# A two-block sequence model on one core: query and key norms as token columns, one tile of depthwise taps on GpSimd, query tiles of heads t and t+4

## The chip, the cores and the metric

One NeuronCore of one Trainium2 chip runs the whole program; the other cores are idle. The metric is the device time of one execution in microseconds. The kernel before was timed three times: median 2538.36 us, from 2531.75 to 2540.13. A trace was taken of one further execution.

The engines are named as the profile names them: PE is TensorE (matmuls; PEld its weight loads), DVE is VectorE, ACT is ScalarE, POOL is GpSimd, SP issues the DMA transfers.

## The reference, cut to what matters

The model has two blocks of two layers each. The change lies in the second block, in its token mixer: for 256 latent and 256 context tokens the normalised input is projected to everything at once, and three branches are computed from it: a gated depthwise convolution of width 31, a two-way mLSTM, and attention with 8 query heads and 2 key heads of 64 channels, whose queries and keys are RMS-normalised per head and rotated.

```python
def token_mixers(hx, hc, cos, sin, want_ctx, w_in, ...):
    cu_x, mqkv_x, mo_x, mg_x, aq_x, ak_x, av_x, bg_x = jnp.split(hx @ w_in, offsets, axis=-1)
...
    conv_x = conformer_conv(cu_x, conv_dw_w, conv_dw_b, conv_ln_w, conv_ln_b, w_conv_out)
...
    k_x = apply_rope(attn_heads(ak_x, ATTN_KV_HEADS, k_norm_w), cos, sin)
    q_x = apply_rope(attn_heads(aq_x, ATTN_HEADS, q_norm_w), cos, sin).reshape(b, n, ATTN_KV_HEADS, ATTN_GROUP, ATTN_HEAD_DIM)
    attn_x = latent_attention(q_x, jnp.concatenate([k_c, k_x], axis=1), jnp.concatenate([v_c, v_x], axis=1)) @ w_attn_out

def conformer_conv(u, dw_w, dw_b, ln_w, ln_b, w_o):
    a, g = jnp.split(u, 2, axis=-1)
    h = dwconv(a * jax.nn.sigmoid(g), dw_w, dw_b)
    return jax.nn.silu(layernorm(h, ln_w, ln_b)) @ w_o
```

Query head h attends with key head h // 4. In the second layer only the latent tokens are wanted at the end, so most of its work is half as wide (256 columns instead of 512).

## The kernel before, in words

Activations lie transposed: channels on the 128 partitions, tokens along the free axis, 512 of them (256 context, then 256 latent). All five engines run one program each, written out by hand in one order for the whole model, and meet through semaphores: `when(name)` is the semaphore value at which a named step is done. Nothing is reordered, so an instruction that waits holds everything behind it on its engine.

**Weights** come through a ring of five slots of 1 MB (1024 rows by 256 columns); SP asks for a slot as soon as the one five places earlier has been used (L606 and the loader around it).

**Strips.** Most projections are computed to more than one part of precision: ScalarE rounds half a slot to `w_high` (L1343), DVE subtracts it from the raw weights to get the low half (`low_part`, L2158), the activations are split in the same way, and TensorE runs three groups of matmuls: high by high, low weights by high activations, high weights by low activations (`split_strip`). One such strip is 128 output channels, half a slot. All matmuls go through the helper at L668. There are three `w_high` buffers, so ScalarE works two strips ahead.

**The stage around the change** (`second_layer`, L973 on TensorE, around L1560 on ScalarE, L2221 on DVE) goes through 29 strips in this order: `cug` and `cua` (the two halves of the convolution's input, eight strips), `mg` (the mLSTM's gates, 16 columns), `mk` (mLSTM keys, eight strips, always 512 wide), `aq` (attention queries, four), `mq` (mLSTM queries, eight). In the second layer `aq` and `mq` are 256 wide.

- DVE forms the gated input `glup` of a convolution tile (`glu`, L2171), then works through the 4 x 31 depthwise taps, four or five after each low half (`taps`, L2175; each tap after the first is one multiply-add of 128x512, L2187). In the middle come the gate sums of the mLSTM (L2190 to L2212, twelve instructions). After the last strip it finishes the taps, copies the gate rows (`gate_rows`, L2214, waits for the last tap) and the gate columns (L2251).
- TensorE, after the last `mq` strip, transposes the gates (L1048), then waits for the squares of keys and queries, multiplies each by a block matrix of ones to have the sum over a head's 64 channels on every partition of that head (L1052 to L1058), projects the first four quarters of the mLSTM's values (`project_values`), rotates keys and queries by a matmul (L1062 to L1069), projects two more quarters, and copies each key head to both halves of the partitions (`kdup`, L1072). Then comes attention; the ten remaining value quarters stand between its steps (L1126).
- ScalarE squares keys and queries only after the gate columns are copied (L1615 to L1621), takes five roots of 128x512 (L1298), and later the exponentials of attention (L1645).
- DVE takes five reciprocals of 128x512 (L2258) and scales keys and queries (L2261), applies the rotation (L2266 to L2280), and in attention takes maxima (L2293, L2295) and scales the probabilities (L2304).
- GpSimd does one thing in this stage: after the last `mq` strip it adds the two parts of the activations together again into `hT` (`whole_again`, L1757, eight adds of 128x512 at L1761), which the value projections read.

## Time and profile before

| | |
|---|---|
| runs, median (lowest to highest) | 2538.36 us (2531.75 to 2540.13) |
| the profiled execution, its own time | 2541.06 us |
| its span, first to last instruction | 2538.9 us |
| mean granted TensorE clock | 0.974 of full speed |
| stage of the change, layer 0 | `cug` from about 745, last `mq` strip ends near 924.6, attention 963.6 to 1036.8 us |
| stage of the change, layer 1 | `cug` from about 1880, last `mq` strip ends near 2003.6, attention 2049.6 to 2107.7 us |

How to read it: times in the rows are microseconds from the start of the span. The trace is of one execution, 2.7 us above the median of the runs. "Busy" leaves out the time in which an engine's instruction waits for a semaphore, but not the time in which an instruction that has started is held up by something else: that shows as a longer instruction. What stands in brackets behind a line of a timeline is the idle time before it and who ended it. A number behind an x is the count of instructions merged into the line, and such a line's length runs from the start of the first to the end of the last.

### The profile page before, as it was taken

Reading aid. Unit: us, or ns where it says so; the run is one execution under the profiler, and the core shown is the slowest. Engines: PE = TensorE matmul, PEld = TensorE weight load, DVE = VectorE, ACT = ScalarE, POOL = GpSimd, SP = SyncE. Lnnn points to the kernel's source line nnn. Section 1 sums busy time; section 2 is a strip of 40 time slices with the busy share of each in tenths; the row PEclk is TensorE's granted clock in tenths of the full one; section 3 lists DMA queues with packets and bytes.
Section 4 is the critical chain, followed back from the end, with each engine's and each line's share of the span. In section 5 each row is a group of like instructions: output and inputs, shape, how many; then the busy total and the mean of one; then the engine's idle time right before and its main releaser. Section 6 shows DMA issues by size and latency. Waiting matters only on the chain.

```text
span 2538.9 us, 33028 instructions
## 1 busy us (share of the span) xinstructions
PE 2424.4 (95%) x13954; PEld 1946.6 (77%) x13954; DVE 1447.5 (57%) x2644; ACT 947.5 (37%) x1558; POOL 21.7 (1%) x23
## 2 busy tenths in 40 slices
PE   7999999999989999999999999999989799998999
PEld 5888888878857777655687768885867678898999
DVE  2565553655645984543434466665257945566985
ACT  3346533366433224324122243331234233444552
POOL 0000000000000010000000000000000100000000
PEclk9999899998989999999999999999989899999999
DMA  9788356875333221101232222232223311264553
GB/s 306 239 265 277 107 162 221 267 251 180 103 115 100 83 83 34 34 25 34 91 116 95 88 66 95 88 96 75 96 68 112 104 50 51 84 199 149 183 179 121
DMA packets 322915, 323.11 MB, mean 127 GB/s; under 512 B 11856, under 2 KB 322384, under 8 KB 322640
## 3 DMA queue, kind: packets, MB, share of 16 engines
q1 hardware_dynamic: 322768, 321.00, 39.6%
q8 instruction: 110, 1.80, 0.3%
q14 instruction: 37, 0.30, 0.0%
HBM read 319.93 MB, written 1.05 MB: 126 GB/s over the span
## 4 chain that ended last, share of the span: by engine, by line
PE 84%; DVE 10%; ACT 3%; DMA 2%; issue 1%; SPq 0%; ACTq 0%
PE ps L668 83%; DVE arena L2187 2%; DMA ring<-w_in 1%; DVE parts L2158 1%; DMA ring<-w_ada 1%; DVE parts L1827 1%; DVE arena L2258 1%; PE ps L1101 1%; ACT w_high L1343 0%; DVE arena L2135 0%; DVE arena L2204 0%; DVE parts L2152 0%; SPq L606 0%; DVE arena L1919 0%; DVE arena L1970 0%
## 5 line engine op out<-in xcount | busy, mean ns | idle before, releaser
L668 PE MATMUL ps<-parts,w_high 128*128 128x256 f32 (+1 forms) x5936 | 1054.5, 327 | 4.0 <-DVE parts L2152 2.4
L668 PEld LDWEIGHTS ps<-parts,w_high 128*128 128x128 f32 x5936 | 886.4, 191 | 128.4 <-issue 19.1
L668 PE MATMUL ps<-parts,parts 128*128 128x256 f32 (+1 forms) x2904 | 535.1, 326 | 17.0 <-DVE parts L2158 9.3
L1343 ACT ACTIVATE w_high<-ring 128x1024 fp32r<-128x1024 f32 (+1 forms) x382 | 388.1, 1024 | 397.1 <-PE ps L668 344.3
L668 PEld LDWEIGHTS ps<-parts,parts 128*128 128x128 f32 x2904 | 438.1, 191 | 70.3 <-DVE parts L2158 11.8
L2158 DVE TENSOR_TENSOR parts<-ring,w_high 128x1024 fp32r<-128x1024 f32 (+2 forms) x262 | 304.2, 1169 | 209.0 <-ACT w_high L1343 208.7
L668 PE MATMUL ps<-hT,ring 128*128 128x512 f32 (+2 forms) x640 | 199.9, 492 | 22.3 <-ACT hT L1551 22.3
L668 PE MATMUL ps<-ring,hT 128*128 128x256 f32 (+1 forms) x896 | 190.5, 372 | 4.0 <-ACT hT L1370 4.0
L668 PEld LDWEIGHTS ps<-hT,ring 128*128 128x128 f32 (+1 forms) x640 | 110.8, 184 | 104.1 <-issue 87.7
L668 PE MATMUL ps<-arena 128*64 128x256 f32 (+7 forms) x928 | 182.1, 395 | 7.5 <-ACT arena L1434 2.3
L668 PEld LDWEIGHTS ps<-ring,hT 128*128 128x128 f32 x896 | 162.2, 194 | 32.4 <-issue 12.1
L668 PEld LDWEIGHTS ps<-arena 128*128 128x128 f32 (+2 forms) x928 | 123.5, 170 | 61.2 <-issue 30.9
L1827 DVE TENSOR_TENSOR parts<-ring,w_high 128x1024 fp32r<-128x1024 f32 x88 | 105.0, 1221 | 104.9 <-ACT w_high L1343 104.9
L2187 DVE SCALAR_TENSOR_TENSOR arena<-arena,cols 128x512 f32<-128x512 f32 (+1 forms) x240 | 155.2, 647 | 7.0
L1742 ACT ACTIVATE arena<-ps 128x512 f32<-128x512 f32 (+1 forms) x88 | 43.2, 491 | 230.0 <-PE ps L668 230.0
L668 PE MATMUL ps<-arena,ring 128*128 128x512 f32 (+1 forms) x304 | 99.3, 485 | 0.0
L668 PE MATMUL ps<-ring,csel 128*32 128x256 f32 x1152 | 74.2, 399 | 17.5 <-DMA ring<-w_ada 15.1
L1707 ACT ACTIVATE arena<-ps,cols 128x512 f32<-128x512 f32 (+1 forms) x48 | 27.8, 581 | 168.1 <-PE ps L668 125.9
L668 PEld LDWEIGHTS ps<-arena,ring 128*128 128x128 f32 x304 | 57.5, 190 | 38.9 <-issue 34.9
L668 PE MATMUL ps<-arena,cst 128*128 128x512 f32 (+4 forms) x168 | 65.8, 533 | 19.5 <-ACT arena L1619 15.3
L668 PEld LDWEIGHTS ps<-ring,csel 128*32 128x32 f32 x1152 | 34.6, 113 | 48.0 <-issue 14.8
L2293 DVE TENSOR_REDUCE arena<-ps 128x1 f32<-128x512 f32 (+1 forms) x48 | 28.6, 597 | 66.5 <-PE ps L668 66.5
(251 smaller groups left out, 1873.0 us busy)
## 6 DMA issues: line engine op xcount, KB each, us to landing
ring<-w_in SPq DMA_DIRECT2D x122, 1024.0 KB, 5.3
ring<-ada_w SPq DMA_DIRECT2D x48, 1024.0 KB, 5.3
ring<-ffn_w_up SPq DMA_DIRECT2D x44, 1024.0 KB, 5.1
ring<-w_ada SPq DMA_DIRECT2D x24, 1024.0 KB, 7.5
ring<-w_out SPq DMA_DIRECT2D x16, 1024.0 KB, 5.1
ring<-ffn_w_down SPq DMA_DIRECT2D x16, 1024.0 KB, 5.1
ring<-w_out SPq DMA_DIRECT2D x16, 512.0 KB, 4.1
ring<-w_mlstm_out SPq DMA_DIRECT2D x8, 1024.0 KB, 5.1
```

Source lines behind the costliest of these rows:

```text
L668: return tensor.matmul(o, a, b, start=first, stop=last)
L1101: i = tensor.transpose(u[:, kb * P:(kb + 1) * P], att_p[:, n % 2, b, kb * P:(kb + 1) * P], ident)
L1343: scalar.activation(half_high(m), half_raw(m), ACT.Copy).then_inc(*a.step(("w_high", m)))
L1707: scalar.activation(sgt[:, n // 2 % 2, n % 2, lo:TT], bank(("bg", l, b, t))[:, lo:TT], ACT.Sigmoid, bias=col(g2, "branch_gate_b_2")[:, gat ...
L1742: scalar.activation(o, bank((name, l, t))[:, lo:TT].rearrange("p (a b) -> p a b", b=SEQ), ACT.Copy).then_inc(*a.step(("upad", l, s, part, ...
L1827: vector.tensor_tensor(half_low(n), half_raw(n), half_high(n).bitcast(F32), ALU.subtract).then_inc(*v.step(("w_low", n)))
L2158: vector.tensor_tensor(half_low(n), half_raw(n), half_high(n).bitcast(F32), ALU.subtract).then_inc(*v.step(("w_low", n)))
L2187: vector.scalar_tensor_tensor(out=o, in0=x, scalar=wk, in1=o, op0=ALU.mult, op1=ALU.add).then_inc(*v.step(("dw", l, t, k), *((("cacc", l, ...
L2258: vector.reciprocal(r, r).then_inc(*v.step(("hr", l, t)))
L2293: vector.tensor_reduce(a_nm[:, at:at + 1], bank(("atts", l, n, b))[:, 0:nk], AX_X, ALU.max, negate=True).then_inc(*v.step(("attx", l, n, b)))
```

## The change

- **Taps.** The last of the four convolution tiles (tile 3) goes to GpSimd: `pool_taps` does each tap as a tensor_scalar into a scratch tile (the last tile of `mq`, not yet used) and an add, each waiting for the one before. DVE keeps three tiles, four taps after each low half, and its last taps come after the rotation. ScalarE's copy of the last `mq` strip waits for tile 3. GpSimd rebuilds `hT` after the taps.
- **Norms.** The squares are taken by ScalarE right behind the query copies, into tiles that are free by then. Between the first and second `mq` slot TensorE multiplies each 128-token block of squares, as weights, by two columns of ones per head half: sums lie as columns, tokens on partitions (`qk_sums`). ScalarE takes the roots of 4 and 16 columns, DVE their reciprocals (after the low half n = 26), and after the second slot TensorE spreads each column over 64 partitions by a matmul with the identity (`qk_spread`). DVE scales keys and queries with it from PSUM. The rotation's matmuls follow the third slot (`qk_turn`). The factor 1/8 of the scores goes into the queries' norm, so the scaling of the maxima and of the exponent go.
- **Heads.** The columns of the query weights are fetched so that tile t holds heads t and t+4, and the rows of the attention output weights to match. The two heads of a tile then need key heads 0 and 1, which lie on the same partition halves, and the key copies (`kdup`) go.
- **Values.** All sixteen value quarters now stand in attention, from its third step on (`quarters`).

The diff, cut to its core:

```diff
+    def query_columns(l, s):
+
+        return [(KT, (2 * j + g) * A_DH, A_DH, rows(w["w_in_2"], l, 0, KT, AQ + (g * 4 + 2 * s + j) * A_DH, A_DH)) for j in range(2) for g in range(A_KV)]
+
+    def head_rows(l, s):
+
+        half = w["w_attn_out_2"].shape[1] // A_KV
+        return [(4, 0, 256, w["w_attn_out_2"][l, g * half:(g + 1) * half, s * 256:(s + 1) * 256].rearrange("(k p) n -> p k n", p=A_DH), 0, g * A_DH, (g + 1) * A_DH) for g in range(A_KV)]
...
+                if part == "aq":
+                    yield (part, l, s), query_columns(l, s)
+                else:
+                    yield whole((part, l, s), w["w_in_2"], l, off + s * 256)
...
+POOL_TILES = (3,)
...
-        rotq = Carve(pb_at)(4, SEQ)
+        rotq = Carve(EM_AT)(4, SEQ)
+        qk_r = kdup[:, 1, 0:40].rearrange("p (a b c) -> p a b c", a=5, b=4)
+
+        def qk_sq(t):
+
+            return (kdup[:, 0, :], em, dn, rr[:, 0, :], rr[:, 1, :])[t]
...
-                project("mq", 4, lo)
+
+                def qk_blocks(t):
+
+                    return range(lo // P if t else 0, 4)
+
+                def qk_sums():
+
+                    u = unit(("qksum", l))
+                    for t in range(5):
+                        pe.wait_ge(*when(("aqsq", l, t - 1) if t else ("aksq", l)))
+                        for b in qk_blocks(t):
+                            at = (4 * t + b) * 2
+                            i = mm(u[:, at:at + 2], qk_sq(t)[:, b * P:(b + 1) * P], const("blk")[:, 0:P:64])
+                    i.then_inc(*pe.step(("full", ("qksum", l))))
+
+                def qk_spread():
+
+                    pe.wait_ge(*when(("qk_r", l)))
+                    for t in range(5):
+                        u = unit(("qkb", l, t))
+                        for b in qk_blocks(t):
+                            for e in range(2):
+                                i = mm(u[e * 64:(e + 1) * 64, b * P:(b + 1) * P], qk_r[:, t, b, e:e + 1].to_broadcast([P, 64]), ident)
+                        i.then_inc(*pe.step(("full", ("qkb", l, t))))
+
+                def qk_turn():
+
+                    u = unit(("rk2", l))
+                    pe.wait_ge(*when(("aknorm", l)))
+                    mm(u[:, 0:SEQ], const("rotb"), ak[:, CTX:TT]).then_inc(*pe.step(("full", ("rk2", l))))
+                    for i2 in range(2):
+                        u = unit(("rq2", l, i2))
+                        pe.wait_ge(*when(("aqnorm", l, 2 * i2)))
+                        pe.wait_ge(*when(("aqnorm", l, 2 * i2 + 1)))
+                        mm(u, const("rotb"), aq[:, 2 * i2:2 * i2 + 2, CTX:TT]).then_inc(*pe.step(("full", ("rq2", l, i2))))
+
+                project_slot("mq", 0, lo)
+                qk_sums()
+                project_slot("mq", 1, lo)
+                qk_spread()
+                project_slot("mq", 2, lo)
+                qk_turn()
+                project_slot("mq", 3, lo)
...
-                u = unit(("kq", l))
-                pe.wait_ge(*when(("aksq", l)))
-                mm(u, const("blk"), sqt[:, 4, :]).then_inc(*pe.step(("full", ("kq", l))))
-                for t in range(4):
-                    u = unit(("qq", l, t))
-                    pe.wait_ge(*when(("aqsq", l, t)))
-                    mm(u[:, lo:TT], const("blk"), sqt[:, t, lo:TT]).then_inc(*pe.step(("full", ("qq", l, t))))
-                for quarter in range(4):
-                    project_values(quarter)
-
-                u = unit(("rk2", l))
-                pe.wait_ge(*when(("aknorm", l)))
-                mm(u[:, 0:SEQ], const("rotb"), ak[:, CTX:TT]).then_inc(*pe.step(("full", ("rk2", l))))
-                for i2 in range(2):
-                    u = unit(("rq2", l, i2))
-                    pe.wait_ge(*when(("aqnorm", l, 2 * i2)))
-                    pe.wait_ge(*when(("aqnorm", l, 2 * i2 + 1)))
-                    mm(u, const("rotb"), aq[:, 2 * i2:2 * i2 + 2, CTX:TT]).then_inc(*pe.step(("full", ("rq2", l, i2))))
-                for quarter in range(4, 6):
-                    project_values(quarter)
-                for g in range(A_KV):
-                    u = unit(("kdup", l, g))
-                    pe.wait_ge(*when(("akrope", l)))
-                    mm(u, const(f"dup{g}"), ak).then_inc(*pe.step(("full", ("kdup", l, g))))
...
-                    pe.wait_ge(*when(("kdup", l, h // 4)))
+                    pe.wait_ge(*when(("akrope", l)))
...
-                    for quarter in quarters(n, len(jobs)):
+                    todo = quarters(n, len(jobs))
+                    for quarter in todo[:1]:
                         project_values(quarter, VALUE_BANKS)
                     att_turn(n)
+                    for quarter in todo[1:2]:
+                        project_values(quarter, VALUE_BANKS)
                     if n % 2 == 0:
                         if n + 2 < len(jobs):
                             att_scores(n + 2)
                         if n:
                             att_values(n - 2)
+                    for quarter in todo[2:]:
+                        project_values(quarter, VALUE_BANKS)
...
+                a.wait_ge(*when(("aqraw", l, 3)))
+                a.wait_ge(*when(("glu", l, DW_T - 1)))
+                scalar.activation(qk_sq(0), ak, ACT.Square).then_inc(*a.step(("aksq", l)))
+                for t in range(4):
+                    scalar.activation(qk_sq(t + 1)[:, lo:TT], aq[:, t, lo:TT], ACT.Square).then_inc(*a.step(("aqsq", l, t)))
                 for t in range(KT):
                     high_parts(mix, half_no[("mq", l, t // 2), t % 2] + 2)
                     a.wait_ge(*when(full(("mq", l, t))))
+                    if t == KT - 1:
+                        a.wait_ge(*when(("cacc", l, DW_T - 1)))
                     scalar.activation(mq[:, t, lo:TT], bank(("mq", l, t))[:, lo:TT], ACT.Copy).then_inc(*a.step(("mq", l, t), read(("mq", l, t))))
+                    if t == 1:
+                        a.wait_ge(*when(full(("qksum", l))))
+                        u = bank(("qksum", l))[:, 0:40].rearrange("p (a b c) -> p a b c", a=5, b=4)
+                        scalar.activation(qk_r[:, 0], u[:, 0], ACT.Sqrt, scale=1.0 / A_DH, bias=eps).then_inc(*a.step())
+                        scalar.activation(qk_r[:, 1:5, lo // P:4], u[:, 1:5, lo // P:4], ACT.Sqrt, scale=1.0, bias=const("eps64")).then_inc(*a.step(("qk_root", l), read(("qksum", l))))
...
+            def pool_taps(l):
+
+                first = 1 if l == DEPTH - 1 else 0
+                turn = mq[:, KT - 1, first * SEQ:TT].rearrange("p (a b) -> p a b", b=SEQ)
+                for t in POOL_TILES:
+                    o = cacc[:, t, first * SEQ:TT].rearrange("p (a b) -> p a b", b=SEQ)
+                    p.wait_ge(*when(("glu", l, t)))
+                    for k in range(DW_K):
+                        wk = col(f"p2b_{l}", "conv_dw_w_2")[:, k * DW_T + t:k * DW_T + t + 1]
+                        x = glup[:, t, first:2, k:k + SEQ]
+                        if k == 0:
+                            gpsimd.tensor_scalar(o, x, wk, col(f"p2a_{l}", "conv_dw_b_2")[:, t:t + 1], ALU.mult, ALU.add).then_inc(*p.step(("dw", l, t, k)))
+                        else:
+                            p.wait_ge(*when(("dw", l, t, k - 1)))
+                            gpsimd.tensor_scalar(turn, x, wk, None, ALU.mult, ALU.bypass).then_inc(*p.step(("tap", l, t, k)))
+                            p.wait_ge(*when(("tap", l, t, k)))
+                            gpsimd.tensor_tensor(o, o, turn, ALU.add).then_inc(*p.step(("dw", l, t, k), *((("cacc", l, t),) if k == DW_K - 1 else ())))
...
-            whole_again(0)
-            whole_again(1)
+            for l in range(DEPTH):
+                pool_taps(l)
+                whole_again(l)
...
-                    for m in range(taps_done[0], min(taps_done[0] + n, DW_T * DW_K)):
+                    for m in range(taps_done[0], min(taps_done[0] + n, POOL_TILES[0] * DW_K)):
...
-                    v.wait_ge(*when(("cacc", l, DW_T - 1)))
+                    v.wait_ge(*when(("cacc", l, 1)))
...
-                    taps(5)
+                    taps(4)
                 gate_sums()
                 for n in range(16, 29):
                     low_part(mix_half + n)
-                    taps(5)
-                taps(DW_T * DW_K)
-                gate_rows()
-                v.wait_ge(*when(full(("mcol", l))))
-                v.wait_ge(*when(full(("mcol", l))))
-                vector.tensor_copy(m_cols, bank(("mcol", l))[:, 0:64].rearrange("p (a b c) -> p a b c", a=4, b=4)).then_inc(*v.step(("mcol", l), read(("mcol", l))))
-
-
+                    taps(4)
+                    if n == 26:
+                        v.wait_ge(*when(("qk_root", l)))
+                        vector.reciprocal(qk_r[:, 0], qk_r[:, 0]).then_inc(*v.step())
+                        vector.reciprocal(qk_r[:, 1:5, lo // P:4], qk_r[:, 1:5, lo // P:4]).then_inc(*v.step(("qk_r", l)))
                 for t in range(5):
+                    c0 = lo if t else 0
                     x = ak if t == 0 else aq[:, t - 1, lo:TT]
-                    r = rr[:, t % 2, (lo if t else 0):TT]
-                    v.wait_ge(*when(("hroot", l, t)))
-                    vector.reciprocal(r, r).then_inc(*v.step(("hr", l, t)))
-                    v.wait_ge(*when(("hr", l, t)))
+                    v.wait_ge(*when(full(("qkb", l, t))))
                     v.wait_ge(*when(("aksq", l) if t == 0 else ("aqsq", l, t - 1)))
-                    vector.scalar_tensor_tensor(out=x, in0=x, scalar=col(g2, "k_norm_w_2" if t == 0 else "q_norm_w_2"), in1=r, op0=ALU.mult, op1=ALU.mult).then_inc(*v.step(("hnorm", l, t), ("aknorm", l) if t == 0 else ("aqnorm", l, t - 1)))
+                    vector.scalar_tensor_tensor(out=x, in0=x, scalar=col(g2, "k_norm_w_2" if t == 0 else "q_norm_w_2"), in1=bank(("qkb", l, t))[:, c0:TT], op0=ALU.mult, op1=ALU.mult).then_inc(*v.step(("aknorm", l) if t == 0 else ("aqnorm", l, t - 1), read(("qkb", l, t))))
+                taps(10)
...
+                taps(DW_T * DW_K)
+                gate_rows()
+                v.wait_ge(*when(full(("mcol", l))))
+                vector.tensor_copy(m_cols, bank(("mcol", l))[:, 0:64].rearrange("p (a b c) -> p a b c", a=4, b=4)).then_inc(*v.step(("mcol", l), read(("mcol", l))))
...
-                        vector.tensor_reduce(a_nm[:, at:at + 1], bank(("atts", l, n, b))[:, 0:nk], AX_X, ALU.max, negate=True).then_inc(*v.step(("attx", l, n, b)))
-                        v.wait_ge(*when(("attx", l, n, b)))
-                        vector.tensor_scalar(a_nm[:, at:at + 1], a_nm[:, at:at + 1], A_DH ** -0.5, None, ALU.mult, ALU.bypass).then_inc(*v.step(("attm", l, n, b)))
+                        vector.tensor_reduce(a_nm[:, at:at + 1], bank(("atts", l, n, b))[:, 0:nk], AX_X, ALU.max, negate=True).then_inc(*v.step(("attm", l, n, b)))
...
-    return [q for q in range(6, 16) if (q - 6) // 2 * jobs // 5 + (q % 2 if jobs > 8 else 0) == n]
+    first = 2
+    at = lambda n: max(0, n - first) * 16 // (jobs - first)
+    return list(range(at(n), at(n + 1)))
```

## Rows read from the trace of the kernel before

**Rows 1.** The page: busy time of each engine, and the chain that ended last, by engine.

```profile
PE 2424.4 (95%) x13954; PEld 1946.6 (77%) x13954; DVE 1447.5 (57%) x2644; ACT 947.5 (37%) x1558; POOL 21.7 (1%) x23
...
PE 84%; DVE 10%; ACT 3%; DMA 2%; issue 1%; SPq 0%; ACTq 0%
```

**Rows 2.** View by windows: stretch, length, PE, PEld, DVE, ACT, POOL busy, clock, DMA.

```profile
850.00:925.00 75.00, 73.87 (x311) 59.26 (x312) 71.88 (x92) 17.01 (x23) 0.29 (x1) 0.96 0.27 84
...
1964.00:2003.50 39.50, 36.24 (x288) 34.59 (x286) 37.96 (x67) 14.28 (x22) 0.00 (x0) 1.00 0.51 160
```

**Rows 3.** View by lines, DVE, 797 to 925 us: busy, mean ns, idle before.

```profile
L2187 DVE SCALAR_TENSOR_TENSOR arena<-arena,cols 128x512 f32<-128x512 f32 x113 | 84.8, 751 | 3.3
L2158 DVE TENSOR_TENSOR parts<-ring,w_high 128x1024 fp32r<-128x1024 f32 x20 | 24.4, 1219 | 5.5 <-ACT w_high L1343 5.4
```

**Rows 4.** Timeline of DVE, layer 0: start, length, instructions.

```profile
797.46 0.69 DVE L2171 TENSOR_TENSOR arena<-ps,arena 128x512 f32<-128x512 f32 x1 [1.68 <-PE ps L668]
...
840.34 0.67 DVE L2194 SCALAR_TENSOR_TENSOR arena<-arena 4x512 f32<-4x512 f32 x1
```

**Rows 5.** Timeline of TensorE, layer 0; a wait ended before a line in brackets.

```profile
851.13 3.78 PE L668 MATMUL ps<-parts,parts 128*128 128x512 f32 x8 [3.42 <-DVE parts L2158]
...
864.84 2.03 PE L668 MATMUL ps<-parts,parts 128*128 128x512 f32 x8
...
920.74 2.03 PE L668 MATMUL ps<-parts,parts 128*128 128x512 f32 x8
```

**Rows 6.** Chain of waits, layer 1: a tap alone, and the first of eight slow.

```profile
2003.41 0.50 DVE arena L2187
...
2003.93 1.38 DVE arena L2187
```

**Rows 7.** Timeline of GpSimd: hT rebuilt in layer 0 and in layer 1.

```profile
924.71 9.84 POOL L1761 TENSOR_TENSOR hT<-parts,parts 128x512 f32<-128x512 f32 x8 [923.67 <-PE ps L668]
...
2003.73 11.10 POOL L1761 TENSOR_TENSOR hT<-parts,parts 128x512 f32<-128x512 f32 x8 [1068.99 <-PE ps L668]
```

**Rows 8.** Timeline of DVE, layer 1.

```profile
1908.48 0.43 DVE L2171 TENSOR_TENSOR arena<-ps,arena 128x256 f32<-128x256 f32 x1 [0.29 <-PE ps L668]
...
1936.73 1.23 DVE L2158 TENSOR_TENSOR parts<-ring,w_high 128x1024 fp32r<-128x1024 f32 x1 [11.62 <-ACT w_high L1343]
```

**Rows 9.** Timeline of TensorE, layer 1: strips, norms, first scores.

```profile
1960.07 2.03 PE L668 MATMUL ps<-parts,parts 128*128 128x512 f32 x8
...
1964.74 1.12 PE L668 MATMUL ps<-parts,parts 128*128 128x256 f32 x8
...
1967.61 1.12 PE L668 MATMUL ps<-parts,parts 128*128 128x256 f32 x8
...
2018.91 5.29 PE L668 MATMUL ps<-arena,cst 128*128 128x512 f32 x10 [14.19 <-ACT arena L1619]
...
2049.57 1.99 PE L668 MATMUL ps<-arena 64*128 64x512 f32 x8 [0.78 <-ACT arena L1631]
```

**Rows 10.** Timeline at the start of attention, layer 0.

```profile
963.63 1.13 PE L668 MATMUL ps<-arena 64*128 64x256 f32 x8 [0.78 <-ACT arena L1631]
...
964.69 3.72 PE L668 MATMUL ps<-ring,hT 128*128 128x256 f32 x16
...
968.25 0.60 PE L1101 MATMUL ps<-cst,arena 128*128 128x128 f32 x4
...
971.22 0.35 DVE L2304 TENSOR_SCALAR arena<-arena 128x256 f32<-128x256 f32 x1
```

**Rows 11.** Chain of waits: the pieces with which the mLSTM begins after attention.

```profile
1036.84 137.78 PE ps L668 x424
...
2107.74 72.68 PE ps L668 x336
```

**Rows 12.** Timeline of TensorE: full weights against three columns.

```profile
123.98 0.95 PE L668 MATMUL ps<-cst,ada_y 128*128 128x3 f32 x8
```

**Rows 13.** The page's DMA issues: KB each, median us to landing.

```profile
ring<-w_in SPq DMA_DIRECT2D x122, 1024.0 KB, 5.3
```

49 lines of the change are left out of this document (18 added, 31 removed).

## Prediction

> **What bounds the kernel now.** I read the page first: TensorE is busy 95% of the span and carries 84% of the chain that ended last, DVE 10%; GpSimd works 21.7 us in all [rows 1]. So an edit pays only where it takes work or idle time from TensorE, or shortens a stretch in which TensorE waits. Then the view by windows for the stage that the diff edits, from the GLU to the query strips: in layer 0 TensorE is busy 73.87 of 75 us and DVE 71.88, two engines at their limit side by side; in layer 1 DVE is the fuller one, 37.96 against 36.24 of 39.5 [rows 2]. The view by lines says with what DVE is full: taps of 0.75 us and low halves of weights of 1.22 us [rows 3]. Then the timelines. A TensorE strip (one half of a weight slot) is three thirds, high by high, low by high, high by low, and the middle third waits for DVE's low half. In layer 0 ten strips take from 864.84 to 920.74, 5.59 us each, and the only stall is the one of 3.42 us ended at 851.13, when DVE came late out of the gate sums begun at 840.34 [rows 4, 5]. In layer 1 the query strips are half as wide, 2.88 us, and after the last one and the transposes TensorE stands still for 14.19 us, until the taps are through and the squares that wait for them [rows 9].
>
> The row that decides for me is in the chain of layer 1. A tap there takes 0.50 us; from 2003.93 on eight in a row take 1.38 us [rows 6]. Those are the eight for which GpSimd rebuilds hT with two-input adds; the adds take 11.10 us against 9.84 us for the same eight in layer 0, 1.39 against 1.23 us each [rows 7]. One tap and one add take turns: the add keeps the tap out for 1.38 - 0.50 = 0.88 us, out of its own 1.23. Both read two SBUF operands.
>
> [...]
>
> **The change part by part.**
>
> *Taps of tile 3 to GpSimd.* DVE loses 31 taps a layer; per strip it now has one low half and four taps, 1.22 + 4 x 0.75 = 4.2 us in layer 0 and 1.22 + 4 x 0.5 = 3.2 us in layer 1. GpSimd gets 1 + 30 x 2 = 61 instructions, each waiting for the one before, from the fourth GLU product on (798.1 and 1908.9 [rows 4, 8]). DVE's low halves, taps and gate sums all have two SBUF inputs. An add of 128x512 keeps them out 0.88 us. The trace has no tensor_scalar on GpSimd: between nothing and an add's 0.88 us; I take 0.44, since it reads half as much. So 0.66 us on average in layer 0, 0.33 in layer 1 where the operands are half as wide. GpSimd needs about 1.23 - 0.88 = 0.35 us between two reads, less than a tap, so while both are busy one GpSimd read goes between any two DVE instructions.
>
> Layer 0: up to the low half that ended the stall at 851.1, DVE issues 4 taps, 7 x (low half + 4 taps), 12 gate sums and the low half, 52 instructions: 3.0 + 29.5 + 9.5 + 1.2 us and 1.4 us of issue gaps, 44.6 us, and 51 reads of 0.66 us are 33.7 us. 798.1 + 44.6 + 33.7 = 876.4, where it was 851: 25 us late. The last ten reads delay the next two strips by another microsecond; from there DVE's 4.2 us are under TensorE's 5.59 and nothing is made up. **Layer 0 loses 26 us.** With the tensor_scalar at nothing it is 15, at 0.88 it is 37; with no collision the stall and the slow strip behind it go, a gain of 6.
>
> Layer 1: four strips at 3.2 + 5 x 0.33 = 4.85 us bring DVE to 1931.6, still ahead of the w_high copy it waits for until 1936.73 (11.62 us of idle before, about 5 now) [rows 8]. Three more strips and the gate sums (9.5 + 12 x 0.33) end at 1964.7, the low half at 1966.2; TensorE wanted it at 1960.07. That is 6.1 us late. GpSimd is then through. From 1966.2 the strips take 4.7 + 11 x 2.88 + 2.0 us [rows 9] and about 1.5 for DVE's pace, up to 2006; before, strips ended near 2003.6. **Layer 1's loop loses 2.4 us**; without collisions it gains 5, with the tensor_scalar like an add it loses 10.
>
> *Norms as token columns.* Added to TensorE among the query strips: the sums, 20 and 12 matmuls of two records with full weight loads, by the nearest row 0.95 us for 8 records [rows 12]: 4.8 and 2.9 us. The spreads, 40 and 24 matmuls, 80 and 48 records of 128 columns: 9.6 and 5.8 us if they run one by one at that rate, half if the two column halves overlap; I take 7.2 and 4.3. The rotation matmuls move in, about 2.5 us a layer. DVE is asked for the reciprocals after a low half, and for five products before the rotation; the last low half can be ready only some 7 us before TensorE asks, so I put 2 us of new waits, from 0 to 4. In all 16.5 and 11.7 us.
>
> *What goes behind the strips.* Layer 0: from the end of the strips (920.74 + 3.8 = 924.6) to the end of attention (1036.8 [rows 11]) are 112.2 us. Attention itself, from the first scores at 963.63, takes 73.2 [rows 10, 11]. It now takes six more quarters of values, 3.5 us each (the line of sixteen records with 3.72 us is one, its tail included): 21 us. At its start nothing covers the softmax any more: scores to turn were 4.6 us with a value quarter inside, so 3.0 idle, and the second turn waits 1.8 for its probabilities [rows 10]. With 1.2 us for the transposes: 1.2 + 73.2 + 21 + 4.8 = 100.2, a gain of 12. Layer 1: 2003.6 to 2107.7 is 104.1; after, 1.2 + 58.2 + 21 + 5.5 = 85.9, a gain of 18.2, which holds the 14.19 us stall.
>
> *Costed at nothing.* The key copies, max scalings and long reciprocals go with the chain just counted. The query slots come in four transfers each and the attention output slots in two, ten more issues a layer on SP's queue, with short rows; a slot lands in 5.3 us now [rows 13] and is asked for some four slots, over 20 us, ahead. If that cover goes, a few us. GpSimd's hT follows the taps on its queue: its 10 us lie beside the start of attention, where the first quarter is asked for about as late.
>
> **Sum.** Layer 0: 26 + 16.5 - 12 = +30.5. Layer 1: 2.4 + 11.7 - 18.2 = -4.1. Together +26.4 us. The profiled execution took 2541.06 us (span 2538.9), 2.7 above the median of the runs, 2538.36; on the median it gives **2565 us**. Lower ends throughout: -6 + 12 - 12 and -5 + 8 - 18, -21 us. Upper ends: 37 + 21 - 12 and 10 + 15 - 18, +53 us.
>
> **Rivals.**
>
> *No collision to speak of* (faster), in the strip loops of both layers. If GpSimd spends longer between its reads than I think, or its reads fall into DVE's waits, the loops give -6 and -5 instead of +26 and +2.4: -6 + 16.5 - 12 and -5 + 11.7 - 18.2, together -13, 2525 us. It decides where a GpSimd pair takes away less than the tap's 0.75 us. For it: DVE idled 11.62 us in layer 1. Against: eight taps of eight were held.
>
> *The tensor_scalar reads without keeping taps out* (slower, less): +15 in layer 0 and about 0 in layer 1, 2551 us.
>
> *GpSimd is too slow* (slower, more). The last query strip's copy on ScalarE waits for tile 3, and the exponentials stand behind it, as do hT and all values. In layer 1 the room is 2018 - 1909 = 109 us for 61 instructions, 1.8 us each. At 2.3 us each it is 31 us late: 2596 us. For it: each waits for the one before. Against: 1.23 us for a wider add.
>
> The Trainium skill (GPSIMD Engine Reference, Engine selection) calls one-input elementwise work on GpSimd roughly line-rate and two-input about twice as slow as VectorE, which speaks for a short tensor_scalar; no row here shows one.
>
> **How the numbers follow.** The collision as read: 0.60. Tensor_scalar free: 0.13, nearly all slower. Too slow: 0.10. No collision: 0.17. A measurement tells 0.3%, 7.6 us, from no change. Faster 0.17, same 0.09, slower 0.74. The range reaches from the no-collision case at 2525 to the far side of the slow one, 2592; about 0.2 is left outside.
>
> **What would show it.** Right: GpSimd busy 60 to 95 us a layer beside the strips; taps in them well over 0.75 us in the mean; a wait of TensorE for a low half of over 20 us in layer 0 near 850 and of some 6 in layer 1 near 1960; no 14 us wait after layer 1's strips; some 5 us idle at the start of attention. Wrong: taps that keep 0.75 and 0.50 us beside GpSimd, or ScalarE waiting for GpSimd at the last query copy.

## The result, and the profile after

The changed kernel takes 2567.94 us (median of 4 runs, 2567.0 to 2570.05); the kernel before, run beside it, 2539.24. The ratio is 1.0109, with a 95% interval from 1.0096 to 1.0121: some 28 us slower. The profiled execution of the changed kernel took 2570.05 us, its span 2568.3, 29.4 more than before's 2538.9.

I cut each span at marks that both kernels have (the first `cug` strip, and the matmul that opens the mLSTM in each layer). Layer 0's stage goes from 293.8 to 316.8 us, the stretch from there to layer 1's mLSTM from 1070.9 to 1073.6. So layer 0 pays, as forecast, and layer 1, forecast 4.1 us shorter, comes out 2.7 longer.

The page of the changed kernel, engines, against [rows 1]:

```profile
PE 2446.8 (95%) x14118; PEld 1968.6 (77%) x14118; DVE 1423.9 (55%) x2528; ACT 941.6 (37%) x1548; POOL 206.3 (8%) x145
```

GpSimd, 21.7 us before, now works 206. The view by windows for the time in which it makes tile 3, layer 0 and layer 1 (length, then PE, PEld, DVE, ACT and POOL busy, clock, DMA share):

```profile
799.00:921.00 122.00, 109.75 (x453) 84.43 (x451) 119.82 (x103) 39.20 (x55) 116.47 (x61) 0.90 0.29 78
1932.60:2006.20 73.60, 70.77 (x339) 54.59 (x338) 62.29 (x80) 30.23 (x44) 68.15 (x61) 0.95 0.42 109
```

In layer 0 VectorE has 2 idle us in 122, although it was relieved of 31 taps; TensorE has 12. The view by lines for GpSimd, layer 0, says how long its instructions are (busy, mean ns):

```profile
L1811 POOL TENSOR_SCALAR arena<-arena,cols 128x512 f32<-128x512 f32 x30 | 68.0, 2267 | 2.9
L1813 POOL TENSOR_TENSOR arena<-arena 128x512 f32<-128x512 f32 x30 | 48.0, 1600 | 2.5
L1808 POOL TENSOR_SCALAR arena<-arena,cols 128x512 f32<-128x512 f32 x1 | 1.2, 1188 | 798.0 <-DVE arena L2230 798.0
```

A pair takes 3.9 us. The chain of waits shows what VectorE does meanwhile (start, us):

```profile
806.07 0.76 DVE arena L2246
...
806.86 1.68 DVE arena L2246
...
808.56 1.07 DVE arena L2246
```

GpSimd's timeline over the same stretch:

```profile
806.45 1.52 POOL L1813 TENSOR_TENSOR arena<-arena 128x512 f32<-128x512 f32 x1
808.08 1.89 POOL L1811 TENSOR_SCALAR arena<-arena,cols 128x512 f32<-128x512 f32 x1
```

A tap by itself 0.76, one beside GpSimd's add 1.68, one beside the tensor_scalar 1.07; then it begins anew. In [rows 3] they take 0.75 in the mean.

TensorE in layer 0, timeline (start, us, the wait before in brackets):

```profile
861.20 3.78 PE L688 MATMUL ps<-parts,parts 128*128 128x512 f32 x8 [11.15 <-DVE parts L2217]
...
900.93 5.76 PE L688 MATMUL ps<-cst,arena 128*128 128x2 f32 x40
...
925.04 5.93 PE L688 MATMUL ps<-cst,arena 128*64 128x128 f32 x80 [5.14 <-DVE arena L2309]
...
943.43 0.67 PE L688 MATMUL ps<-arena,cst 128*128 128x256 f32 x2 [1.09 <-DVE arena L2315]
944.75 3.61 PE L688 MATMUL ps<-arena,cst 128*128 128x512 f32 x4 [0.65 <-DVE arena L2315]
```

Strip 16's wait for its low half, 3.42 us in [rows 5], is 11.15; then come the sums, the spreads behind 5.14 us of wait for the reciprocals, and the rotation. In layer 1 the 14.19 us wait of [rows 9] is gone, and these have come:

```profile
2010.12 2.73 PE L688 MATMUL ps<-cst,arena 128*128 128x2 f32 x24
...
2022.67 4.51 PE L688 MATMUL ps<-cst,arena 128*64 128x128 f32 x48 [2.48 <-DVE arena L2309]
...
2035.63 3.79 PE L688 MATMUL ps<-arena,cst 128*128 128x256 f32 x6 [2.52 <-DVE arena L2315]
...
2052.29 0.66 PE L1137 MATMUL ps<-cst,arena 128*128 128x128 f32 x4 [3.10 <-DVE arena L2359]
```

### The profile page after: what moved, and what is told of

Same layout as the page of the kernel before. It is cut to its first block, busy times and chain, and to the rows that moved or that the text cites. A ratio compares the mean times of both kernels' runs of the same rounds, so it can differ in the third digit from the quotient of the medians.

```text
span 2568.3 us, 33362 instructions
## 1 busy us (share of the span) xinstructions
PE 2446.8 (95%) x14118; PEld 1968.6 (77%) x14118; DVE 1423.9 (55%) x2528; ACT 941.6 (37%) x1548; POOL 206.3 (8%) x145
## 4 chain that ended last, share of the span: by engine, by line
PE 82%; DVE 12%; DMA 2%; ACT 2%; issue 1%; SPq 0%; ACTq 0%
PE ps L688 81%; DVE arena L2246 5%; DVE parts L2217 2%; DMA ring<-w_in 1%; DMA ring<-w_ada 1%; DVE parts L1886 1%; PE ps L1137 1%; DVE arena L2263 1%; ACT w_high L1383 1%; DVE arena L2194 0%; DVE parts L2211 0%; SPq L626 0%; DVE parts L1926 0%; DVE arena L2271 0%; DVE arena L2029 0%
## 5 line engine op out<-in xcount | busy, mean ns | idle before, releaser
L688 PE MATMUL ps<-parts,parts 128*128 128x256 f32 (+1 forms) x2904 | 536.5, 326 | 24.7 <-DVE parts L2217 16.9
L1808 POOL TENSOR_SCALAR arena<-arena,cols 128x512 f32<-128x512 f32 (+1 forms) x2 | 1.9, 948 | 1760.8 <-DVE arena L2230 1760.8
L1811 POOL TENSOR_SCALAR arena<-arena,cols 128x512 f32<-128x512 f32 (+1 forms) x60 | 106.8, 1780 | 5.9
L1813 POOL TENSOR_TENSOR arena<-arena 128x512 f32<-128x512 f32 (+1 forms) x60 | 76.7, 1279 | 5.0
```

Of the source, the lines that this page charges most:

```text
L688: return tensor.matmul(o, a, b, start=first, stop=last)
L1808: gpsimd.tensor_scalar(o, x, wk, col(f"p2a_{l}", "conv_dw_b_2")[:, t:t + 1], ALU.mult, ALU.add).then_inc(*p.step(("dw", l, t, k)))
L1811: gpsimd.tensor_scalar(turn, x, wk, None, ALU.mult, ALU.bypass).then_inc(*p.step(("tap", l, t, k)))
L1813: gpsimd.tensor_tensor(o, o, turn, ALU.add).then_inc(*p.step(("dw", l, t, k), *((("cacc", l, t),) if k == DW_K - 1 else ())))
```

## The experiments

Two theories stood after this. One: GpSimd's reads of SBUF hold VectorE, and TensorE waits for VectorE. Two: the norms' matmuls and waits among the strips are the loss. The runs take the change apart into relieving VectorE, GpSimd's reads, the norms' move, and the heads in pairs. "Stage" is layer 0's, from the first `cug` strip to the mLSTM, and "stretch" runs from there to layer 1's mLSTM: 293.8 and 1070.9 before, 316.8 and 1073.6 changed. Stage, stretch and waits are of one traced execution each; times and ratios are of all runs. A "low wait" is a wait of TensorE for a strip's low half. The diffs are cut to their core, and so are the ends of lines (`.then_inc(...)`).

### The norms and heads without GpSimd

```diff
-POOL_TILES = (3,)
+POOL_TILES = ()
-                    taps(4)
+                    taps(5)
```

> The change without GpSimd's tile: all 124 taps on DVE again, five after each low half, the rest behind the norms; norms as columns, heads and values as in the change. Theory 1 (GpSimd's reads keep DVE out, and that costs layer 0 some 15 us): taps back at 0.75 us, the stall before layer 0's strip near 850 back at about 3.4 us, the wait for the spread under 2.5 us, 2543 to 2554 us. Theory 2 (the added matmuls and the waits for the norms carry the loss, GpSimd little): within 5 us of the change, 2563 us or more.

Measured: 2562.28 us against 2542.37, ratio 1.0085 (1.0070 to 1.0100). Stage 303.8, stretch 1082.5. So most of the loss is there without GpSimd. That is above the first theory's range and just under the second's. TensorE's waits in layer 1, from 1980 us (total, times, longest):

```profile
PE ps L688 <- DVE arena L2336: 8.4, 1, 8.4
PE ps L688 <- DVE arena L2307: 4.9, 1, 4.9
PE ps L688 <- DVE arena L2313: 3.0, 1, 3.0
```

All are VectorE's: the gate columns behind the last taps, the reciprocals, the products. The taps kept their 0.75 us. With all the taps on it, VectorE is late for each thing that is asked of it behind the moved norms.

### GpSimd's taps without the norms

```diff
+POOL_TILES = (3,)
...
-                    taps(5)
+                    taps(4)
```

> The kernel before with only the last tile of taps on GpSimd; ScalarE's copy of the last query strip waits for it, four taps after each low half on DVE. Theory 1: layer 0 loses some 15 us in its strips, layer 1 loses its 14 us wait behind the strips, together 2535 to 2550 us. Theory 2: layer 0 loses under 4 us and layer 1 gains 14, 2530 us or less.

Measured: 2539.29 us, ratio 0.9992 (0.9982 to 1.0002): nothing. But two things cancel: the stage is 304.2, 10 us longer, the stretch 1060.3, 10.6 shorter. The waits of layer 0 and of layer 1 from 1980 us:

```profile
PE ps L669 <- DVE parts L2180: 13.9, 4, 12.7
...
PE ps L669 <- ACT arena L1622: 2.9, 1, 2.9
```

The low half's wait in layer 0 grows from 3.42 to 12.7; the 14.19 us wait in layer 1 shrinks to 2.9.

### The changed kernel, GpSimd only writing

```diff
-                            gpsimd.tensor_scalar(turn, x, wk, None, ALU.mult, ALU.bypass)
+                            gpsimd.memset(turn, 0.0)
...
-                            gpsimd.tensor_tensor(o, o, turn, ALU.add)
+                            gpsimd.memset(o, 0.0)
```

> The change with each of GpSimd's 61 tap instructions a layer turned into a memset of the same output: it leaves out the taps of tile 3 and reads no operand. Theory 1 (it is the reading of two-operand instructions on both sides that collides): DVE's taps in layer 0 back at 0.75 to 0.8 us in the mean from 1.13, the wait for the low half at most 4 us from 11.1, some 12 to 18 us less than the change. Rival (anything that GpSimd does on SBUF slows DVE, its writes too): taps stay above 0.95 us while the memsets run.

Measured: 2539.86 us, ratio 0.9993 (0.9983 to 1.0003). Stage 293.9, stretch 1066.8; the longest wait for a low half in layer 0 is 0.7 us. VectorE's taps in layer 0:

```profile
L2246 DVE SCALAR_TENSOR_TENSOR arena<-arena,cols 128x512 f32<-128x512 f32 x83 | 62.2, 750 | 2.2
```

Writes leave them at 0.75. So GpSimd's reads are worth some 28 us of the changed kernel's time, against the 12 to 18 that I expected; in the two traces it is 22.9 us in layer 0 and 6.8 in layer 1. And a kernel with the norms moved and VectorE relieved for nothing is no faster than before.

### Which of GpSimd's two instructions holds VectorE

Only the adds left, the tensor_scalars as memsets:

```diff
-                            gpsimd.tensor_scalar(turn, x, wk, None, ALU.mult, ALU.bypass)
+                            gpsimd.memset(turn, 0.0)
```

> The change with only the 30 tensor_scalars a layer turned into memsets; the adds stay, so tile 3 is not the convolution. Theory 1 with the hold of an add at 0.9 us: slow taps of about 1.65 us, one after each add, none of 1.0 to 1.1; if the tensor_scalar held 0.3 us in the change, the mean tap goes from 1.13 to about 1.0 or less. If the tensor_scalars were what slowed DVE, the taps of 1.65 us are gone.

Only the tensor_scalars left, the adds as memsets:

```diff
-                            gpsimd.tensor_tensor(o, o, turn, ALU.add)
+                            gpsimd.memset(o, 0.0)
```

> The changed kernel with GpSimd's adds of the tile-3 taps written as memsets of the same tile, so that of a pair only the tensor_scalar still reads SBUF (the sum of tile 3 is left out). Theory 1 (the tensor_scalar holds a VectorE instruction by about 0.33 us): VectorE's taps in layer 0 beside it have a mean between 0.80 and 0.95 us (the unchanged kernel's 1.13, with the adds alone 0.98), the wait of TensorE's strip 16 on its low half is below 5 us, layer 0's stage is between 295 and 304 us, and the time between 2540 and 2552 us. Theory 2 (only the add holds VectorE, the tensor_scalar nothing): taps at 0.75 to 0.78 us, stage 293.5 to 295 us, time 2538 to 2542 us, as with both written as memsets.

Measured, one run each: adds alone 2558.11 us, stage 316.9, longest low wait 15.3; tensor_scalars alone 2544.23, stage 300.8, low wait 3.7. VectorE's taps and low halves from 797 to 925 us, first with the adds alone:

```profile
L2246 DVE SCALAR_TENSOR_TENSOR arena<-arena,cols 128x512 f32<-128x512 f32 x71 | 70.6, 994 | 1.9
L2217 DVE TENSOR_TENSOR parts<-ring,w_high 128x1024 fp32r<-128x1024 f32 x19 | 29.7, 1564 | 12.5 <-ACT w_high L1383 12.5
```

then with the tensor_scalars alone:

```profile
L2246 DVE SCALAR_TENSOR_TENSOR arena<-arena,cols 128x512 f32<-128x512 f32 x81 | 68.2, 842 | 2.2
L2217 DVE TENSOR_TENSOR parts<-ring,w_high 128x1024 fp32r<-128x1024 f32 x20 | 24.4, 1219 | 23.7 <-ACT w_high L1383 23.7
```

Taps and low halves held: 71 x 0.244 + 19 x 0.344 = 23.9 us over 30 adds, 0.8 each (with the gate sums, held too, near 1.0); and 81 x 0.092 = 7.5 us over 30 tensor_scalars, 0.25 each (with the gate sums 0.3). The chains of waits from 803 to 840 us agree: with the adds alone taps of 1.67 to 1.72 us stand among taps of 0.75, and none of 1.0 to 1.1; with the tensor_scalars alone it is 1.03 to 1.11 among 0.75. The tensor_scalar does hold VectorE, as the first theory had it, by about a third of what an add does. The adds alone cost layer 0 as much as both together, since a pair with a memset is shorter (0.53 + 1.85 us in the mean) and the 30 adds come closer together, most of them ahead of strip 16. In layer 1 neither alone costs anything that shows (stretch 1067.5 and 1066.8, and 1066.8 with writes only); both together cost the 6.8 us.

### What the relief is worth by itself

The kernel before, with tile 3's taps off VectorE, and GpSimd writing memsets in their place, so that tile 3 is left out:

```diff
+                            gpsimd.memset(turn, 0.0)
...
+                            gpsimd.memset(o, 0.0)
...
-                    taps(5)
+                    taps(4)
```

> The kernel before with tile 3's taps taken from VectorE and not made elsewhere: GpSimd only writes memsets of the same tiles (tile 3 of the taps is left out); norms, heads and key copies as before. It gives what relieving VectorE is worth at most. Theory 1 (the norms' move costs on TensorE about what it saves behind the strips, so that the changed kernel with memsets instead of taps, 2539.9, kept nothing of the relief): relief alone gives 13 to 20 us, all of layer 1's wait of 14.2 but about 3, and layer 0's 3.4 and its slow strip: 2519 to 2527 us, and the difference to the changed kernel with memsets is the norms' price, 13 to 20 us. Theory 2 (the relief is worth little and the norms' move nothing either way): 2534 to 2540 us.

Measured: 2517.17 us against 2541.84, ratio 0.9904 (0.9888 to 0.9919). Stage 289.9, stretch 1052.0. The gain of 24.7 us is above what I expected. With the changed kernel whose GpSimd only writes it prices the norms and heads (with the values, which moved with them) on a relieved VectorE: 0.9993 - 0.9904, some 23 us lost by the runs; of the 19.9 us between the two traces 4.1 lie in layer 0 and 14.8 in layer 1. And it prices GpSimd's reads where the norms were left in place: 0.9992 - 0.9904, some 22 us, so that the reads took back nearly all that the relief gave.

### The heads in pairs alone

```diff
-                for g in range(A_KV):
-                    u = unit(("kdup", l, g))
...
-                            mm(u, aq[part, h // 2, c0 + b * P:c0 + (b + 1) * P], kdup[part, h // 4, 0:nk])
+                            mm(u, aq[part, h // 2, c0 + b * P:c0 + (b + 1) * P], ak[part, 0:nk])
```

> The kernel before with the third part of the change alone: query tiles hold the heads t and t+4, scores read the keys themselves and the two matmuls and two copies that double the keys are gone; norms and taps as before. Theory 1 (what it takes from TensorE's path is the two matmuls, 1.88 us, the 0.78 us wait on their copies and a part of ScalarE's copies behind them): 2.5 to 4.5 us less in each layer from the strips' end to the first scores, 2530 to 2535 us. Theory 2 (the query weights come in pieces of 64 columns, the short packets make a slot late and the strips wait): a wait of the strips on their slot, and a time at or above that of the kernel before.

Measured: 2536.74 us, ratio 0.9978 (0.9969 to 0.9987), 5.6 us less: the gain is there, its size just short of the first theory. Stage 290.4, stretch 1068.5, 3.4 and 2.4 us less; the short packets cost nothing that shows. So this part of the change helps, and if the gain is the same where the norms are moved, the norms' move alone costs 23 + 5.6, about 28 us. That sum was not measured, and no run parts the norms' place from the place of the values, which moved into attention with them.

### Other ways to take away layer 1's wait

GpSimd in layer 1 alone, on the kernel before (the diff is against the run with GpSimd's taps in both layers; VectorE's taps follow):

```diff
             for l in range(DEPTH):
-                pool_taps(l)
+                if l:
+                    pool_taps(l)
```

> The kernel before with one part of the change in layer 1 alone: tile 3's taps go to GpSimd there, in layer 0 VectorE keeps all of them; norms as before. Theory 1 (GpSimd's reads cost layer 0 its 10 us because VectorE is busy there, and layer 1 has slack, so that the relief of the 14.2 us wait is kept): layer 0's stage stays at 293.8 within 1 us, the stretch between the mLSTM starts falls from 1070.9 to about 1060.3 us as in the run with GpSimd in both layers, and the time is 2526 to 2532 us, a ratio of 0.995 to 0.997. Theory 2 (layer 1's gain in that run was only layer 0's lateness coming back): time within 3 us of the kernel before.

Measured: 2532.26 us, ratio 0.9971 (0.9961 to 0.9980); stage 293.0, stretch 1060.4. The first theory holds: the gain in layer 1 is real, and layer 0's loss goes with GpSimd.

No GpSimd, but VectorE's taps ahead in layer 1, where it idled 11.62 us [rows 8]:

```diff
-                    taps(5)
+                    taps(5 if not lo or n > 12 else 10)
...
-                    taps(5)
+                    taps(5 if not lo else 4)
```

> The kernel before, nothing on GpSimd, norms as they were; only in layer 1 VectorE takes ten taps instead of five behind each of the low halves 9 to 12, and four instead of five behind those from 16 on, so that the last tap ends earlier. Theory 1 (layer 1's 14.2 us wait of TensorE is VectorE's taps standing at the end of the loop, and VectorE has idle time earlier in that loop): the wait falls under 5 us, layer 1's stretch between the two mLSTM starts falls from 1070.9 to 1057 to 1063 us, and the time by 8 to 14 us, to 2525 to 2532 us. Theory 2 (the taps ahead make low halves late there, and the wait only moves to the strips): low waits of 5 us and more in layer 1 and a time within 4 us of the kernel before.

Measured: 2528.0 us, ratio 0.9958 (0.9943 to 0.9973); stretch 1057.2, and of the 14.2 us wait 5.7 are left:

```profile
PE ps L668 <- ACT arena L1619: 5.7, 1, 5.7
```

The time is as the first theory had it, the wait a little longer. Moving taps within VectorE's own queue gives more than moving them to GpSimd in both layers (0.9992) and at least as much as in layer 1 alone (0.9971; the intervals overlap). With the heads in pairs on top, both diffs together:

> The heads in pairs t and t+4 without key copies, and the taps of layer 1 ahead, both on the kernel before. If the two gains lie at different places of the path (layer 1's loop, and the stretch between strips and scores) they add: 2528.0 less 5 to 9, 2519 to 2523 us. If the copies lie beside the wait on the norms' roots, only the one gain shows: 2526 to 2529 us.

Measured: 2520.86 us, ratio 0.9920 (0.9907 to 0.9934). The gains add. This kernel beats both, by 21 us the one before and by 47 the changed one.

Splitting the gate sums too, on the run with taps ahead:

```diff
-                gate_sums()
+                gate_sums([0])
                 for n in range(16, 29):
                     low_part(mix_half + n)
+                    if n == 16:
+                        gate_sums([1])
```

> As the run with taps ahead in layer 1, and besides in both layers the gate sums are split: the first direction's before low half 16, the second's behind it, so that low half 16 is not behind both. Theory 1 (layer 0's 3.4 us wait of strip 16 is the gate sums in front of its low half): that wait falls below 1.5 us, and layer 0's stage from 293.8 to 289 to 292 us; the time is 2 to 5 us under that of the run with taps ahead alone. Theory 2 (VectorE is late by its whole load, not by the order): the wait moves to strip 17 and the time is within 1.5 us of that run.

Measured: 2523.26 us, ratio 0.9942 (0.9925 to 0.9958), an interval that overlaps that of the run without the split. The time is 4.7 us lower, within the 2 to 5 of the first theory but not clear of noise, and its mechanism failed: the stage is 295.8, not 289 to 292. Strip 16's wait fell to 1.2 us, but TensorE now waited 6.2 us for the squares behind the gate columns in layer 0, where it had waited 1.1:

```profile
PE ps L668 <- ACT arena L1619: 6.2, 1, 6.2
PE ps L668 <- DVE parts L2158: 1.2, 1, 1.2
```

### The reciprocals one strip earlier, in the changed kernel

```diff
-                    if n == 26:
+                    if n == 25:
                         v.wait_ge(*when(("qk_root", l)))
```

> The changed kernel with the two short reciprocals of the norms taken one strip earlier on VectorE, behind the taps of low half 25 instead of 26; the roots are there by then (907.2 in layer 0, where the taps behind low half 25 end at 919.4). Theory 1 (TensorE's wait ahead of the spreads, 5.14 us in layer 0 and 2.5 in layer 1, is only that the reciprocals stand one strip too late in VectorE's order): the wait falls below 1.5 us in both layers and the time by 5 to 8 us, to 2560 to 2563 us. Theory 2 (it is the lateness that the collision with GpSimd left on VectorE, and whatever TensorE asks of VectorE next is late by it): the wait comes back at the next low half, at the rotation or at the attention's start, and the time is within 3 us of the changed kernel, 2565 to 2571 us.

Measured: 2554.89 us, ratio 1.0061 (1.0047 to 1.0074), 13 us less than the changed kernel: more than either theory said. Stage 308.4, stretch 1069.5. The wait ahead of the spreads fell to 2.19 us in layer 0 and is gone in layer 1, and did not come back behind it. TensorE, layer 0:

```profile
897.64 4.52 PE L688 MATMUL ps<-cst,arena 128*128 128x2 f32 x40
...
917.17 4.59 PE L688 MATMUL ps<-cst,arena 128*64 128x128 f32 x80 [2.19 <-DVE arena L2309]
...
934.21 0.67 PE L688 MATMUL ps<-arena,cst 128*128 128x256 f32 x2 [1.07 <-DVE arena L2315]
935.52 1.10 PE L688 MATMUL ps<-arena,cst 128*128 128x512 f32 x2 [0.65 <-DVE arena L2315]
936.84 1.10 PE L688 MATMUL ps<-arena,cst 128*128 128x512 f32 x2 [0.22 <-DVE arena L2315]
```

Most of the rest of layer 0's 8.4 us lies in rows that have only become shorter: sums 4.52 for 5.76, spreads 4.59 for 5.93, rotation 1.10 and 1.10 for 3.61. The view by windows at the spreads and at the rotation, first the changed kernel, then this one, has the granted clock (third column from the end):

```profile
920.00:930.00 10.00, 4.96 (x66) 4.96 (x68) 8.87 (x12) 1.48 (x2) 1.74 (x1) 0.83 0.33 105
...
940.00:950.00 10.00, 8.27 (x25) 4.70 (x24) 9.72 (x17) 0.60 (x1) 0.00 (x0) 0.83 0.33 105
```

```profile
910.00:920.00 10.00, 7.81 (x74) 6.52 (x74) 9.86 (x11) 2.51 (x4) 8.95 (x5) 1.00 0.33 105
...
930.00:940.00 10.00, 8.06 (x30) 5.09 (x29) 9.82 (x17) 0.60 (x1) 0.00 (x0) 1.00 0.33 105
```

Behind the wait of 5.14 us TensorE went through the spreads partly at the lower of its two levels (1.2 GHz), behind that of 2.19 at the upper (2.4): over the spreads themselves the granted clock is 0.76 (925.0 to 931.0) and 1.00 (917.2 to 921.7), over the sums 0.77 (900.9 to 906.6) and 1.00 (897.6 to 902.1). The rotation differs in the same way, though the waits right ahead of it are alike (1.09 and 0.65 us, and 1.07, 0.65 and 0.22); why the clock fell in the one and not in the other these rows don't say. The sums, like strip 16 with its low wait (12.7 us here, 11.15 in the changed kernel), come ahead of the moved reciprocals, so the 1.24 us of the sums can't come from the wait that the edit shortens. So the gain is a wait shortened by 2.95 us in layer 0 and 2.48 in layer 1, and a clock that stayed up; how much of the second belongs to the first is open.

## Why the prediction was right, point by point

The forecast was 2565, measured 2567.94; the likeliest case, the collision as read, is what happened: GpSimd's reads hold VectorE, and layer 0 pays for it. That the sum came within 3 us is in part luck, for its terms were less right: GpSimd's reads were put 10 us too high, the norms in layer 1 some 7 too low. Each is set against a difference of two runs, in the two stretches:

| term | forecast, us | measured, us | from |
|---|---|---|---|
| relief of VectorE, layer 0 | -6 | -3.9 | relief alone, before |
| relief, layer 1, the 14.19 us wait included | -5 - 14.2 = -19.2 | -18.9 | the same |
| norms and heads, layer 0 | 16.5 - 12 = +4.5 | +4.1 | writes only, relief alone |
| norms and heads, layer 1 | 11.7 - 4.0 = +7.7 | +14.8 | the same |
| GpSimd's reads, layer 0 | 26 + 6 = +32 | +22.9 | changed, writes only |
| GpSimd's reads, layer 1 | 2.4 + 5 = +7.4 | +6.8 | the same |
| before and behind both stretches | 0 | +3.7 | |
| sum (of unrounded terms) | 26.4 | 29.4 | spans: 29.4 |

The last 2.9 us of the 3.7 lie behind layer 1's mLSTM: 429.3 us in the one trace of before and 430.2 to 432.2 in all thirteen others, so they are more that trace's than the change's. The measured terms depend on the order in which the parts are added: without relief the norms and heads cost 10.0 and 11.6 us in the two layers, with it 4.1 and 14.8.

**The hold.** Forecast 0.88 us by an add and 0.44 by a tensor_scalar, 1.32 a pair. In the changed kernel 1.68 - 0.76 = 0.92 and 1.07 - 0.76 = 0.31, 1.23 a pair. Right for the add, from eight taps in [rows 6]. The value of 0.44, taken between nothing and 0.88, was high by 0.13. By the Trainium skill (SBUF — State Buffer, Who interferes with whom) a VectorE instruction with two SBUF inputs contends with a GpSimd instruction that reads SBUF and not with one that only writes: the memsets, with taps at 0.75 us, agree.

**How often.** This step failed: I had GpSimd ready for its next read within a tap, 51 reads up to strip 16's low half and 33.7 us of holds. GpSimd's pair took 3.9 us, not 2.5, and three VectorE instructions go by in it. In the 61 us to strip 16 that is some 16 pairs, 20 us. TensorE waited there for 11.15 us instead of the 3.42 + 25 that I had, and GpSimd was busy for 116 us in layer 0, above the 60 to 95 that I had named as a sign. But GpSimd also went on until 921, where I had it done two strips after strip 16, so VectorE, whose last five low halves under it begin at 895.12 to 919.40, 6.1 us apart, stayed above TensorE's 5.59 and came late a second time, for the reciprocals. The prediction's "from there DVE's 4.2 us are under TensorE's 5.59" was wrong. In layer 1, where I had the low half 6.1 us late, three low waits came to 3.2 us (1.92, 0.91 and 0.35).

**What TensorE gets.** Sums 5.76 (forecast 4.8) and 2.73 (2.9), spreads 5.93 (7.2) and 4.51 (4.3): near enough. The waits of 2 us were 5.14 + 1.74 in layer 0 and 2.48 + 2.52 in layer 1: beyond the 0 to 4 that I gave them, and the sum held because GpSimd's term was too large by 9. In layer 0 the first is GpSimd's: with writes only the two are 0.7 + 1.9. In layer 1 they stay, 2.2 + 2.5.

**Behind the strips.** Layer 0 gained 11, forecast 12. In layer 1 the forecast was 18.2, the stall of 14.19 included, so 4.0 from the move itself. Against the relieved kernel the move gives next to nothing there: 92.65 us from strips' end to mLSTM with relief alone, 92.5 with writes only. The six quarters took 21 us, as put. TensorE waits 7.6 us inside attention where it waited 1.9 with relief alone, 5.7 more for the 5.5 that I had. Of the 7.6 us 5.3 are the softmax at the start, with nothing left to cover it, the others ScalarE's copies of values. What I had not put is the clock behind these waits. TensorE, layer 1, first with relief alone, then with writes only:

```profile
2036.93 1.99 PE L669 MATMUL ps<-arena 64*128 64x512 f32 x8
```

```profile
2019.45 0.66 PE L1137 MATMUL ps<-cst,arena 128*128 128x128 f32 x4 [3.10 <-DVE arena L2359]
...
2021.91 3.78 PE L688 MATMUL ps<-arena 64*128 64x512 f32 x8
2027.16 1.94 PE L1137 MATMUL ps<-cst,arena 128*128 128x128 f32 x8 [1.46 <-DVE arena L2357]
```

Scores took 3.78 us for 1.99, a turn 1.94 for 1.04, the first quarter 4.39 for 3.6, together 3.5 us; the granted clock there (2021.9 to 2029.0) is 0.50, the lower level, against 1.00 with relief alone (2036.9 to 2047.0). In the changed kernel it is 0.73 (2054.0 to 2060.4), and only the scores, 3.64 us, are about as slow. In the strips of layer 1 the move adds 15.0 us where I had 11.7, mostly by waits of 4.7 us for the 2 that I had put. These two are layer 1's mis-sized terms: 15.0 - 0.2 = 14.8 for 11.7 - 4.0 = 7.7. One reading of mine was off without harm: 1036.84 and 2107.74, where I let attention end, are the starts of its last matmuls; the mLSTM opens at 1038.72 and 2109.62. The same 1.9 us are missing on both sides of the gain.

**The rivals.** No collision, 13 us faster than before: with GpSimd's reads taken away the ratio says 1.8, so its price was wrong too, by 7 us of norms in layer 1 and 2 of relief in layer 0 above all. Tensor_scalar free: it holds about a third as long as an add, and the adds alone gave 2558 (one run), not 2551. GpSimd too slow: it took 1.2 us an instruction in layer 1, under the 1.8 from which ScalarE's copy would wait for it, and no wait for it shows.

## What to carry to other kernels

Work handed to an idle GpSimd is not off VectorE when VectorE's instructions read two operands from SBUF and GpSimd's read SBUF too: price the hold per pair and count how many pairs fall ahead of the next thing that TensorE asks of VectorE. Here the relief was worth 25 us; GpSimd's reads took 22 of it back with the norms left in place, and cost 28 in the changed kernel. Moving layer 1's taps into VectorE's own idle time gave 11 us at no such price. And before moving a chain in among the matmuls that were to cover it, ask what cover the place it leaves will lose: attention without value quarters at its start waited 7.6 us where it had waited 1.9, and 5.3 of that for its first softmax.

## What the runs showed of the hardware that I had not expected

- A GpSimd tensor_scalar of 128x512 took 1.57 us with VectorE idle (two of them, in the run with the tensor_scalars alone) and mostly 1.88 and more beside VectorE's work in the changed kernel (mean 2.27; the first, with the bias, took 1.19). The two-operand add of the tile is shorter: 1.23 with VectorE mostly idle [rows 7], 1.60 in the mean beside its work. The Trainium skill (GPSIMD Engine Reference, Engine selection) has two-input elementwise work on GpSimd as about twice as slow as VectorE, one-input as roughly line-rate. The trace agrees for the add, 1.23 against VectorE's 0.69, and not for the tensor_scalar, 1.57 against 0.54. A memset of the tile takes 0.53.
- It holds VectorE less, 0.31 us, than the add does, 0.92, though it runs longer.
- The same 40 sums took 5.76 us in the changed kernel and 4.52 with the reciprocals one strip earlier, the rotation 3.61 and 1.10 + 1.10, at a granted clock of 0.77 and 1.00 over the sums, 0.66 (943.4 to 948.4) and 1.00 (934.2 to 938.0) over the rotation: two kernels that differ in one line's place differ by 13 us, of which the shortened wait explains 5.4.
